# Deferring the gated norm of the state-space branch into the next token block's convolution

**Trace summary.** One profiled execution on the slowest core, in us unless ns is written; L12 is line 12 of the kernel. 1 busy time (PEld: TensorE's weight loads), 2 busy tenths in 40 slices (PEclk: granted clock), 3 DMA queues, 4 the chain that ended last, 5 costly groups with the idle time before them and its releaser, 6 DMA issues.

```text
span 1525.9 us, 19458 instructions; the slowest of 8 cores (1517.3 to 1525.9 us)
## 1 busy us (share of the span) xinstructions
PE 1100.9 (72%) x5618; PEld 510.3 (33%) x5712; DVE 853.0 (56%) x1410; ACT 790.2 (52%) x1539; POOL 68.2 (4%) x62
## 2 busy tenths in 40 slices
PE   2696566666739788888999756566673878888896
PEld 0243333333313233333444332333331333333342
DVE  1554766656653665554566475666665365555355
ACT  2414463646435477777231346464643547777723
POOL 0001000011000000000000101001100000000000
PEclk9998877778869799999999888788886979999998
DMA  8711000001301000000221100000130100000023
GB/s 167 157 28 28 1 0 2 1 1 25 53 11 28 1 1 1 1 1 11 36 42 29 28 1 1 1 0 1 25 52 11 28 1 1 1 1 1 1 93 129
DMA packets 30838, 38.12 MB, mean 25 GB/s; under 512 B 2304, under 2 KB 21776, under 8 KB 30736
## 3 DMA queue, kind: packets, MB, share of 16 engines
q0 software_dynamic: 20016, 18.71, 8.4%
q1 hardware_dynamic: 10720, 18.17, 3.9%
HBM read 47.19 MB, written 8.40 MB: 36 GB/s over the span
## 4 chain that ended last, share of the span: by engine, by line
PE 57%; DVE 14%; ACT 13%; issue 10%; DMA 5%; DVEq 0%; ACTq 0%; POOL 0%; SPq 0%; POOLq 0%
PE ps L243 52%; ACT scr_sb L254 7%; DVE scr_sb L266 5%; DVE scr_sb L257 5%; ACT xn_sb L254 4%; PE ps L240 3%; DMA xT_sb<-xT 3%; ACT L254 2%; DVE scr_sb L272 1%; PE ps L246 1%; DMA scr_sb<-pos_f 1%; ACT scr_sb L270 1%; DMA rowb_sb<-rowv 0%; DVEq L165 0%; DVE scr_sb L263 0%
## 5 line engine op out<-in xcount | busy, mean ns | idle before, releaser
L243 PE MATMUL ps<-xn_sb,ring 128*128 128x512 bf16 (+3 forms) x2034 | 499.0, 381 | 89.2 <-DVE scr_sb L257 58.2
L243 PE MATMUL ps<-scr_sb,cb_sb 128*128 128x512 bf16 x632 | 249.2, 413 | 119.0 <-ACT scr_sb L254 113.8
L254 ACT ACTIVATE xn_sb<-ps 128x512 bf16<-128x512 f32 (+1 forms) x504 | 262.3, 536 | 128.7 <-PE ps L243 115.3
L243 PEld LDWEIGHTS ps<-xn_sb,ring 128*128 128x128 bf16 x2080 | 198.2, 100 | 359.1 <-issue 173.1
L257 DVE TENSOR_TENSOR scr_sb<-ps,scr_sb 32x512 f32<-32x512 f32 (+6 forms) x384 | 213.5, 584 | 177.7 <-PE ps L243 58.2
L254 ACT ACTIVATE scr_sb<-ps 128x512 f32<-128x512 f32 (+3 forms) x364 | 180.6, 501 | 191.1 <-PE ps L243 109.9
L266 DVE SCALAR_TENSOR_TENSOR scr_sb<-scr_sb,vec_sb 128x512 f32<-128x512 f32 (+1 forms) x248 | 189.0, 779 | 64.5 <-ACT scr_sb L270 29.2
L254 ACT ACTIVATE scr_sb<-scr_sb 128x768 f32<-128x768 f32 (+4 forms) x236 | 131.5, 571 | 89.5 <-DVE scr_sb L257 76.3
L243 PE MATMUL ps<-xn_sb,scr_sb 128*128 128x512 bf16 (+3 forms) x476 | 140.3, 353 | 28.7 <-ACT xn_sb L254 27.6
L243 PEld LDWEIGHTS ps<-scr_sb,cb_sb 128*128 128x128 bf16 x656 | 63.9, 100 | 206.9 <-issue 165.2
L254 ACT ACT_TABLE_LOAD x49 | 62.9, 1283 | 110.8 <-PE ps L243 49.7
(11 more groups left out here) (56 smaller groups left out, 782.7 us busy)
## 6 DMA issues: line engine op xcount, KB each, us to landing
ring<-w_in POOLq DMA_DIRECT2D x8, 1024.0 KB, 8.7
xT_sb<-xT SPq DMA_DIRECT2D x32, 256.0 KB, 7.6
outT<-xT_sb SPq DMA_DIRECT2D x32, 256.0 KB, 2.5
ring<-w_out POOLq DMA_DIRECT2D x4, 1024.0 KB, 9.1
ring<-w_in POOLq DMA_DIRECT2D x2, 896.0 KB, 7.6
ring<-w_in POOLq DMA_DIRECT2D x2, 768.0 KB, 8.3
ring<-w_in POOLq DMA_DIRECT2D x2, 524.0 KB, 11.9
scr_sb<-pos_f SPq DMA_DIRECT2D x8, 128.0 KB, 2.7
```

The source lines that it names most:

```text
L243: S.op(PE, lambda e: e.matmul(out, lhsT=lhsT, rhs=rhs, start=start, stop=stop), reads=reads, writes=[pkey])
L254: S.op(eng, lambda e: e.activation(out=out, in_=in_, func=func, **kw), reads=reads, writes=writes)
```

**Starting point.**

- time, median of 6 runs: 1530.67 us
- profiled execution: time, span: 1527.54 us, 1525.9 us
- TensorE busy (matmul): 72% of the span
- VectorE busy: 56%
- ScalarE busy: 52%
- granted TensorE clock, mean of this core: 0.892 of full speed
- TensorE busy, 180 to 220 us: 29.38 of 40 us, clock 0.79
- TensorE busy, 220 to 260 us: 22.00 of 40 us, clock 0.83
- TensorE busy, 500 to 740 us (attention): 202.64 of 240 us, clock 0.97

**Task.**

```python
xbc = jnp.concatenate([s_x, s_b, s_c], axis=-1)
xbc = jax.nn.silu(causal_depthwise_conv(xbc, conv_w) + conv_b)      # 7 x 128 channels, 4 taps
...
la = (dt * a)                                                       # per head and token
a_cs = jnp.cumsum(la, axis=-1)                                      # within chunks of 128 tokens
scores = jnp.einsum('bclhn,bcshn->bhcls', cc, bc) * segsum_exp(a_cs)
...
y = ssd_chunked(xh, dt, a, bh, ch) + xh * d_skip[:, None]
g = (y * jax.nn.silu(s_z)).reshape(b, s, SSD_GROUPS, D_SSD // SSD_GROUPS)
g = rmsnorm(g, norm_g.reshape(SSD_GROUPS, D_SSD // SSD_GROUPS), SSD_NORM_EPS)
```

**Modification.** The gated norm is cut into three functions, `gate_A` (gate and squares), `gate_B1` (the sums of squares on TensorE, then Ln and Exp) and `gate_B2` (the product into `yT`). For blocks 0 to 2 they run inside the next block's convolution: `gate_A` ahead of it, `gate_B1` behind the first two projections and the first evacuation, `gate_B2` behind the first group's taps. For block 3 all three run behind the loop. The decays of chunks 0 and 1 move from ahead of the convolution to behind it. The convolution takes the B and C groups first and the x groups last, because the norm of the block before still needs `xsT`. The norm's temporary tiles move to the buffers `Eb`, `dL` and `Rf` of the decays.

```diff
@@ -457,7 +457,40 @@
             Btoks = [SC.bf16("Btok%d" % i, 256) for i in range(2)]
             cdbs = [SC.f32("cdb%d" % i, 6) for i in range(4)]
             Sb, k_Sb = SC.bf16("Sb", 384)
-            sqB = [(MTs[0][0][:, 0:512], MTs[0][1]), (MTs[1][0][:, 0:512], MTs[1][1]), (CdTs[0][0][:, 0:512], CdTs[0][1])]
+            sqB = [(Ebs[0][0][:, 0:512], Ebs[0][1]), (Ebs[1][0][:, 0:512], Ebs[1][1]), (Rf.bitcast(BF16)[:, 0:512], k_Rf)]
+            gt = [(tsz, k_tsz), (acc, k_acc), (Rf[:, 256:768], k_Rf)]
+            zbank = (5, 1, 7)
+            plan = {0: [(0, ones_b), (1, gsel[0])], 1: [(0, gsel[1]), (1, gsel[2]), (2, gsel[3])],
+                    2: [(1, gsel[4]), (2, ones_b)]}
+
+            def gate_A(tbx):
+                for j in range(3):
+                    pz = zbank[j]
+                    g_, kg_ = gt[j]
+                    AC(g_, ps[pz][:, :], AF.Silu, [], [PK(pz), kg_])
+                    xs_j = xsT[:, j * 512:(j + 1) * 512]
+                    STT(DVE, xs_j, xs_j, VC(V_SD + j), yv[:, j * 512:(j + 1) * 512], ALU.mult, ALU.add, [k_xs, "vec"] + yvk, [k_xs])
+                    TT(DVE, xs_j, xs_j, g_, ALU.mult, [k_xs, kg_], [k_xs])
+                    AC(sqB[j][0], xs_j, AF.Square, [k_xs], [sqB[j][1]])
+
+            def gate_B1(tbx):
+                for oc in range(3):
+                    pn = 3 + oc
+                    lst = plan[oc]
+                    for i, (kc, g_ap) in enumerate(lst):
+                        MM(ps[pn][:, :], g_ap, sqB[kc][0], i == 0, i == len(lst) - 1, ["cb", sqB[kc][1]], PK(pn))
+                for oc in range(3):
+                    pn = 3 + oc
+                    g_, kg_ = gt[oc]
+                    AC(g_, ps[pn][:, :], AF.Ln, [], [PK(pn), kg_], scale=1.0 / 192.0, bias=1e-5)
+                    AC(g_, g_, AF.Exp, [kg_], [kg_], scale=-0.5)
+
+            def gate_B2(tbx):
+                for oc in range(3):
+                    g_, kg_ = gt[oc]
+                    STT(DVE, YT(2 + oc, tbx * 512, 512), xsT[:, oc * 512:(oc + 1) * 512], VC(V_SNG + oc), g_,
+                        ALU.mult, ALU.mult, [k_xs, kg_, "vec"], [("yT", 2 + oc)])
+
             rb = l * 12
             AC(Abr, rowb[:, rb + 6:rb + 12], AF.Exp, ["rowb"], [k_A])
             TS(DVE, Abr, Abr, -1.0, None, ALU.mult, None, [k_A], [k_A])
@@ -512,26 +545,28 @@
                     AC(dL, dL, AF.Exp, [k_dL], [k_dL])
                     AC(dsa, dsa, AF.Exp, [k_dsa], [k_dsa])
 
-                decay(0)
-                decay(1)
                 S.mark('L%d_B%d_conv' % (l, tb))
                 cbank = (0, 1, 5, 6)
 
-                def conv_proj(cc):
-                    sl, c0 = ccmap[cc]
-                    proj(cbank[cc % 4], sl, c0, 128, tb)
-
-                def conv_evac(cc):
-                    raw, k_raw = raws[cc % 2]
-                    pidx = cbank[cc % 4]
+                corder = (3, 4, 5, 6, 0, 1, 2)
+
+                def conv_proj(p):
+                    sl, c0 = ccmap[corder[p]]
+                    proj(cbank[p % 4], sl, c0, 128, tb)
+
+                def conv_evac(p):
+                    cc = corder[p]
+                    raw, k_raw = raws[p % 2]
+                    pidx = cbank[p % 4]
                     CP(ACT, raw[:, 0:3], halo[:, cc * 3:cc * 3 + 3], [k_halo], [k_raw])
                     AC(raw[:, 3:515], ps[pidx][:, :], AF.Copy, [], [PK(pidx), k_raw])
-                    ac_, k_ac = (accC, kaccC) if cc % 2 == 0 else (tszC, ktszC)
+                    ac_, k_ac = (accC, kaccC) if p % 2 == 0 else (tszC, ktszC)
                     AC(ac_, ps[pidx][:, :], AF.Copy, ["vec"], [PK(pidx)] + k_ac, scale=VC(V_SCW + cc * 4 + 3))
 
-                def conv_back(cc):
-                    raw, k_raw = raws[cc % 2]
-                    ac_, k_ac = (accC, kaccC) if cc % 2 == 0 else (tszC, ktszC)
+                def conv_back(p):
+                    cc = corder[p]
+                    raw, k_raw = raws[p % 2]
+                    ac_, k_ac = (accC, kaccC) if p % 2 == 0 else (tszC, ktszC)
                     wv = lambda k: VC(V_SCW + cc * 4 + k)
                     CP(ACT, halo[:, cc * 3:cc * 3 + 3], raw[:, 512:515], [k_raw], [k_halo])
                     STT(DVE, ac_, raw[:, 2:514], wv(2), ac_, ALU.mult, ALU.add, [k_raw, "vec"] + k_ac, k_ac)
@@ -545,15 +580,24 @@
                         dst, kd = CT[:, (cc - 5) * 512:(cc - 4) * 512], k_CT
                     AC(dst, ac_, AF.Silu, ["vec"] + k_ac, [kd], bias=VC(V_SCB + cc))
 
+                if tb > 0:
+                    S.mark('L%d_B%d_gate' % (l, tb - 1))
+                    gate_A(tb - 1)
                 conv_proj(0)
                 conv_proj(1)
                 conv_evac(0)
-                for cc in range(7):
-                    if cc + 2 < 7:
-                        conv_proj(cc + 2)
-                    if cc + 1 < 7:
-                        conv_evac(cc + 1)
-                    conv_back(cc)
+                if tb > 0:
+                    gate_B1(tb - 1)
+                for p in range(7):
+                    if p + 2 < 7:
+                        conv_proj(p + 2)
+                    if p + 1 < 7:
+                        conv_evac(p + 1)
+                    conv_back(p)
+                    if p == 0 and tb > 0:
+                        gate_B2(tb - 1)
+                decay(0)
+                decay(1)
                 if tb == NTB - 1:
                     sC0_pre = load_ring(win_d[l][:, 2310:2758], 448, s0)
                 S.mark('L%d_B%d_chunks' % (l, tb))
@@ -604,7 +648,6 @@
                     CP(ACT, yv.rearrange("p (j t) -> p j t", j=3)[:, :, t0:t0 + 128],
                        ps[6][:, 0:384].rearrange("p (j l) -> p j l", j=3), [], [PK(6)] + yvk)
 
-                zbank = (5, 1, 7)
                 front(0)
                 for c in range(4):
                     if c + 2 < 4:
@@ -618,30 +661,10 @@
                     back(c)
                 if tb + 1 < NTB:
                     dt_stage(tb + 1)
-                S.mark('L%d_B%d_gate' % (l, tb))
-                gt = [(tsz, k_tsz), (acc, k_acc), (tsz, k_tsz)]
-                for j in range(3):
-                    pz = zbank[j]
-                    g_, kg_ = gt[j]
-                    AC(g_, ps[pz][:, :], AF.Silu, [], [PK(pz), kg_])
-                    xs_j = xsT[:, j * 512:(j + 1) * 512]
-                    STT(DVE, xs_j, xs_j, VC(V_SD + j), yv[:, j * 512:(j + 1) * 512], ALU.mult, ALU.add, [k_xs, "vec"] + yvk, [k_xs])
-                    TT(DVE, xs_j, xs_j, g_, ALU.mult, [k_xs, kg_], [k_xs])
-                    AC(sqB[j][0], xs_j, AF.Square, [k_xs], [sqB[j][1]])
-                plan = {0: [(0, ones_b), (1, gsel[0])], 1: [(0, gsel[1]), (1, gsel[2]), (2, gsel[3])],
-                        2: [(1, gsel[4]), (2, ones_b)]}
-                for oc in range(3):
-                    pn = 3 + oc
-                    lst = plan[oc]
-                    for i, (kc, g_ap) in enumerate(lst):
-                        MM(ps[pn][:, :], g_ap, sqB[kc][0], i == 0, i == len(lst) - 1, ["cb", sqB[kc][1]], PK(pn))
-                for oc in range(3):
-                    pn = 3 + oc
-                    g_, kg_ = gt[oc]
-                    AC(g_, ps[pn][:, :], AF.Ln, [], [PK(pn), kg_], scale=1.0 / 192.0, bias=1e-5)
-                    AC(g_, g_, AF.Exp, [kg_], [kg_], scale=-0.5)
-                    STT(DVE, YT(2 + oc, tb * 512, 512), xsT[:, oc * 512:(oc + 1) * 512], VC(V_SNG + oc), g_,
-                        ALU.mult, ALU.mult, [k_xs, kg_, "vec"], [("yT", 2 + oc)])
+            S.mark('L%d_Bgate_last' % l)
+            gate_A(NTB - 1)
+            gate_B1(NTB - 1)
+            gate_B2(NTB - 1)
             sC = [sC0_pre, load_ring(win_d[l][:, 2758:3142], 384, s1)]
             sD = [load_ring(wout_d[l][:, 0:512], 512, s2), None]
             if stop_after == "B":
```

**After the run.** Change in run time: -1.2%.

| | before | after |
|---|---|---|
| time, median | 1530.67 us | 1512.42 us |
| ratio to before, 95% interval | | 0.9883 [0.9867, 0.9899] |
| profiled execution: time, span | 1527.54, 1525.9 us | 1512.42, 1510.9 us |

The change made the kernel faster by 1.17%, which is 1530.67 x 0.0117 = 17.9 us; the forecast was 1504 us, about 27 us less, with a range of 1489 to 1521. The ratios here leave disturbed executions out, the medians do not.

What follows compares the result with a forecast made beforehand. A serial chain over ScalarE, VectorE and TensorE was taken as the bound; some 4.3 us for each of six later blocks plus about 0.5 to 3 us per layer's first block gave about 27 us: 1504 us, between 1489 and 1521.

Steps and rivals of the forecast that it cites:

- a serial chain over three engines bounds branch B: Between two blocks' chunks, a serial chain over ScalarE, VectorE and TensorE, not any busy engine, was said to bound the kernel.
- the first chunk starts about 3 us earlier after the squares of the norm: Squares ending at 195.9 us to first chunk: the chunks were to start near 228 us instead of 231.1.
- The start of the sum: From the squares at 195.9 us: two evacuations, a table load, six Ln and Exp; second group's taps at about 203.9.
- six groups of 2.4 us: Convolution at VectorE's pace, 2.4 us per group; with a last SiLU of about 1.4 us it ends at 219.5.
- The decays behind the convolution: Rest of both decays, moved behind the convolution, was put at 6.7 us ahead of the chunks.
- the clock gives 1 to 2.5 us in each block: Chunk 2's mask products, 2.90 us after TensorE idles, 1.58 once worked; decays just ahead may give back 1 to 2.5.
- the load as a cost behind the convolution: Behind the convolution's last SiLU, a table load and the first decay exponential were counted at 1.9 us.
- each layer's first block gains 0.5 to 3 us: In each layer's first block only the decays move; the gain was put at about 0.5 to 3 us.
- The way to be slower: Decays and a table load behind the convolution delay all eight blocks; 2 us lost each gives about 1547; slower: 0.07.

**Why the direction was right and the size was not.**

**The main cause.** The change gained 17.9 us (ratio 0.9883), where about 27 were forecast, through two things. First, the decays of chunks 0 and 1 now stand right ahead of the chunks. ScalarE then loads its Exp table there, and TensorE is at work there, so the stretch from chunk 0's front to chunk 1's takes 4.89 us and not 6.31, in eight blocks: 11.4 us. Moving the decays alone took the kernel to 1524.07 us (ratio 0.9955), 6.9 us less, although it put 0.7 us into the way to the chunks of each later block. Second, deferring the norm, with the new order of groups and the other buffers, made the other 11 us (0.9883 / 0.9955). It took 1.65 us out of that way in each of six blocks, about 1.2 because the convolution's first evacuation goes ahead of the norm's Ln and Exp, and about 0.6 because the gate's first VectorE instruction no longer runs beside GpSimd's product for the decays (0.74 us in place of 1.34). That split was read from the traces, not tested.

**That a serial chain over three engines bounds branch B: right.** Engine time hardly changed (TensorE 72% to 74% of the span, VectorE 56% to 57%), and the time went with the waits.

**That the first chunk starts about 3 us earlier after the squares of the norm: too much.** It was 0.4 us in the block read, 35.2 to 34.8, and 0.2 us as the mean of all later blocks and cores. Counted from the dt stage it was 0.9, of which 0.7 lie ahead of the squares, at the gate, where nothing had been forecast. The start of the sum held: the second group's taps were put 8.0 us after the squares and came at 7.9. The step that failed is the term "six groups of 2.4 us", 14.2 us for eighteen taps; they took 16.7, from 198.36 to 215.09. Two of GpSimd's products for the decays now run under those taps: three taps took 3.33 us beside one and 2.46 without. The two taps that met a product took 1.61 and 2.02 us in place of 0.75, and both ended 0.54 us behind the product's end. The Trainium skill, page "SBUF — State Buffer", section "SBUF: two separate sides", says that a VectorE instruction with two SBUF inputs and a GpSimd instruction that reads SBUF take one port pair in turns, each for its whole length; taps that end a fixed time behind the product agree with it. The decays behind the convolution also took 7.4 us and not 6.7, at a mean granted clock of 0.55, little over the 1.2 GHz level: one of their products took 2.95 us where the same one had taken 2.22 before. Over all later blocks and cores they took 6.8 to 7.5 us.

**Not a new loss.** With GpSimd's product left out the changed kernel took 1505.49 us and the kernel before 1518.94; by the ratios that is 7.6 and 12.2 us less. So VectorE's collisions with that product had been there all along, at the norm and elsewhere, and the old chain of 35.2 us was read with them in it, while the new one was put together from taps without any. That is a part of the error only: without the product in either kernel, the way from the last square to chunk 0's front is 33.8 us before and 33.4 after (means of the later blocks), still not 3 us shorter. In the changed kernel the taps of the block read then wait 1.03 us for ScalarE, which loads the SiLU table in the middle of the convolution. The sum had no such term; with the product in place the load lies hidden behind the slow taps.

**That the clock gives 1 to 2.5 us in each block: the size came out, the reason did not.** The forecast saw twelve mask products (the matmuls that add a decay's mask) at 2.90 us after idle time and 1.58 once TensorE had worked, and took the block read for the rule. It was not: in the old kernel chunk 2's mask products took 2.90 us in 18 of 64 cases (eight blocks, eight cores) and 1.58 in 43. As a mean over the 64, the stretch from front to front fell from 6.45 to 4.93 us. Only 0.35 of that lies behind the first Exp of chunk 2's decay, where the mask products are; 1.17 lie ahead of it. There, in all 64, the old kernel's Exp started 0.01 us behind the load of its table, 1.28 us. The step that failed is that the slow mask products hold that stretch: the table load does, for most of it. With that load made early by an Exp of six columns, the old kernel took 1518.74 us (ratio 0.9932), and the Exp came 1.28 us sooner (2.61 us after the front and not 3.89).

Forty extra matmuls ahead of the chunks raised the granted clock from 0.53 to 0.90 of the full 2.4 GHz up to that Exp, and the time stayed (ratio 0.9991, interval 0.9961 to 1.0021). The Trainium skill, page "TensorE: Matmul & The Clock Gate", Part 1, says that the clock has two levels and that how busy the engine has been sets which; the products of 2.87 us after idle time and 1.51 us after the extra matmuls agree. The Exp came only 0.2 us sooner, as it still had to load its table; TensorE idled meanwhile, and behind the Exp its clock was no higher than before (0.81 against 0.84) and the mask products took 2.12 us against 1.96. With the early load and the matmuls together the old kernel took 1514.30 us (0.9895). The forecast had counted the load as a cost behind the convolution and missed that it left the other place, so it was lucky in the size of this term.

**That each layer's first block gains 0.5 to 3 us: wrong in layer 0, at the low end in layer 1.** There is no norm to hide there. Chunk 0 started 1.4 and 0.4 us later, the next front came 1.2 us sooner, and the time from the first block's dt stage to the next went from 59.12 to 59.34 us and from 59.53 to 58.77. The forecast's 27 us already took the low end for these two blocks (6 x 4.3 + 2 x 0.5).

**The way to be slower,** that decays behind the convolution delay the chunks, was real: 0.7 us per later block with the decays moved alone. The 1.34 us that this gave back from front to front was more.

**Not settled.** The stage sums of one execution come to 15.1 us beside 17.9 from the timed runs, which go by the slowest core. The deferred norm without the late decays, and the new order of the groups alone, were not tried: the norm's new buffers are those of the decays.

**What to carry to other kernels.**

Where a chain alternates between engines, ask of each wait what else stands behind it: here lifting the low clock alone gave nothing, because TensorE then idled behind a table load and its clock fell again; lifting the table load alone gave 10 us, both 16. Look for table loads that stand behind a wait, and load the table early with a tiny instruction in a place where ScalarE is free; one such instruction per block brought more than half of what this rebuilding did. Before a gain read in one block is multiplied, look whether the other blocks and cores show it: the slow mask products stood in 18 cases of 64. Price the new order with the collisions and the table loads that it will have.

**What the runs showed of the hardware that was not expected.**

ScalarE's table load does not run while the instruction that needs it waits. In the kernel with the extra matmuls ScalarE was through with its copy at 232.60, idle for 1.21 us on a wait for VectorE, and only then loaded the table, from 233.80 to 235.08. In the kernel before, the Exp of chunk 2's decay started 0.01 us behind the end of the load in all eight blocks of all eight cores, and with the load made early it came 1.28 us sooner. So the load adds to the wait in full.

The Trainium skill, page "ScalarE: Activation LUTs", section "What ACT_TABLE_LOAD costs", gives about 1283 ns for the load, and the trace's 1.28 us agrees. The Trainium skill adds there about 1380 ns of drain to each switch. Nothing of that kind shows here: the SiLU ended at 215.96, the load began at 215.98 and the Exp at 217.28.

A raised clock can be lost again before it pays. With forty extra matmuls ahead of it, TensorE entered the stretch at a granted clock of 0.90 in place of 0.53 and took 1.51 us for a product in place of 2.87; then it idled for 2.0 us on average ahead of the mask products, which wait for ScalarE's Exp and so for its table load; its clock over the mask products was 0.78 (0.86 in the kernel before), and the time of the kernel was unchanged to within 0.4%.
